# One loop behind one branch for further expert chunks, and a rearranged attention and convolution tail, in a hybrid decoder trunk

## What was changed

The branches of the four further chunks become one branch on whether there is any, with a loop over the chunks in it. What was fixed per chunk (the buffer of a piece, the count that a wait compares with) is worked out from the loop's register, and in a further chunk the buffers are counted from its own first piece. On VectorE the four convolution rows are added to one, and the four rows of squares as well, and TensorE multiplies each sum by ones once. The parts of the mix are made in another order on ScalarE and VectorE, and the first unit of the output projection takes the attention rows before the convolution rows.

```diff
@@ -551,20 +551,24 @@
 
             return raw_lo[u % RAW][:, :]
 
-        def slot(i, k):
-            return (PER_ITEM * i + k) % MOE_RAW
-
-        def landed(i, k):
-            return 16 * ((PER_ITEM * i + k) // MOE_RAW + 1)
+        def slot(i, k, further=False):
+            return k % MOE_RAW if further else (PER_ITEM * i + k) % MOE_RAW
+
+        def landed(i, k, further=False):
+            if not further:
+                return 16 * ((PER_ITEM * i + k) // MOE_RAW + 1)
+            s = k % MOE_RAW
+            before, each = len(range(s, NE * PER_ITEM, MOE_RAW)), len(range(s, PER_ITEM, MOE_RAW))
+            return nth(i, 16 * each, 16 * (before + k // MOE_RAW + 1 - NE * each))
 
         def item_of(b):
-            return 2 * b[0] if b[0] < NE // 2 else b[0] + NE // 2
-
-        def moe_hi(b, k):
-            return whi[(U_OUT_O + (PER_ITEM * b[0] + k) % MOE_HI) % HI]
-
-        def moe_lo(b, k):
-            return moe_raw_lo[slot(item_of(b), k)][:, :]
+            return 2 * b[0]
+
+        def moe_hi(b, k, further=False):
+            return whi[(U_OUT_O + (k if further else PER_ITEM * b[0] + k) % MOE_HI) % HI]
+
+        def moe_lo(b, k, further=False):
+            return moe_raw_lo[slot(2 * b[0], k, further)][:, :]
 
         def tile_of(rows, n):
...
@@ -652,7 +656,7 @@
             w_down = [a["moe_w_down"][0][:, sum(WIDTHS[0:s]):sum(WIDTHS[0:s + 1]), :]
                       .rearrange("e (q p j) m -> e q p j m", p=128, j=2) for s in range(STEPS)]
 
-            def load_expert(i, e, first=False):
+            def load_expert(i, e, first=False, further=False):
 
                 def load(k, src, kk):
                     if first and k < 6:
@@ -663,11 +667,13 @@
                         sp.wait_ge(unit_used, U_MOE - 1)
                     elif first and k < MOE_RAW:
                         sp.wait_ge(unit_used, U_MOE)
+                    elif further and k < MOE_RAW:
+                        sp.wait_ge(unit_used, nth(i, PER_ITEM, U_MOE))
                     else:
 
                         sp.wait_ge(unit_used, nth(i, PER_ITEM, U_MOE + k - MOE_RAW + 1))
-                    sp.dma_start(moe_raw[slot(i, k)][:, :].rearrange("p (k m) -> p k m", k=kk), src)\
-                        .then_inc(moe_full[slot(i, k)], 16)
+                    sp.dma_start(moe_raw[slot(i, k, further)][:, :].rearrange("p (k m) -> p k m", k=kk), src)\
+                        .then_inc(moe_full[slot(i, k, further)], 16)
 
                 for s in range(STEPS + 1):
                     if s < STEPS:
@@ -690,9 +696,9 @@
                 load_expert(n, expert_of(n))
             sp.wait_ge(head_ready, 2)
             extra = sp.value_load(head_i[0:1, 0:1], min_val=0, max_val=MAX_EXTRA)
-            for j in range(MAX_EXTRA):
-                with sp.If(extra > j):
-                    load_expert(NE + j, expert_of(NE + j))
+            with sp.If(extra > 0):
+                with sp.Fori(0, extra) as j:
+                    load_expert(j + NE, expert_of(j + NE), further=True)
             for n in range(4):
                 c, part = n // 2, slice(512 * (n % 2), 512 * (n % 2) + 512)
                 sp.wait_ge(acc_added, 4 * extra + (4 * NE - 3 + n))
...
@@ -899,17 +905,22 @@
                     act.wait_ge(ln_scaled, c + 1)
                     act.activation(uin[:, c], cacc[:, c], ACT.Identity, scale=half_ln[:, c:c + 1],
                                    bias=half_ln[:, CT + c:CT + c + 1]).then_inc(ln_out, 1)
+                def ln_high(c):
+                    act.wait_ge(ln_silu, c + 1)
+                    act.activation(mix_hi[:, c], uin[:, c], ACT.Copy).then_inc(ln_hi, 1)
+
+                high(0)
+                weights(3)
+                high(1)
                 for c in range(CT):
                     act.wait_ge(ln_out, c + 1)
                     act.activation(scr[:, c], uin[:, c], ACT.Tanh).then_inc(ln_tanh, 1)
-                weights(3)
-                for c in range(CT):
-                    act.wait_ge(ln_silu, c + 1)
-                    act.activation(mix_hi[:, c], uin[:, c], ACT.Copy).then_inc(ln_hi, 1)
-                high(0)
-                high(1)
                 high(2)
+                ln_high(0)
+                ln_high(1)
                 high(3)
+                ln_high(2)
+                ln_high(3)
                 act.preload_act_table_set("natural_log_exp_and_others")
 
             def gates(j):
...
@@ -971,22 +982,23 @@
                 for d in afters(u):
                     after(d)
 
-            def split_item_hi(b, k):
-
-                i = item_of(b)
-                act.wait_ge(moe_full[slot(i, k)], landed(i, k))
-                if b[0] == 0 and k < MOE_HI:
+            def split_item_hi(i, b, k, further=False):
+
+                act.wait_ge(moe_full[slot(i, k, further)], landed(i, k, further))
+                if further and k < MOE_HI:
+                    act.wait_ge(unit_used, nth(i, PER_ITEM, U_MOE))
+                elif k >= MOE_HI:
+                    act.wait_ge(unit_used, nth(i, PER_ITEM, U_MOE + k - MOE_HI + 1))
+                elif i == 0:
                     act.wait_ge(unit_used, U_OUT_O + k + 1)
-                elif k < MOE_HI:
+                else:
                     act.wait_ge(unit_used, U_MOE + PER_ITEM * (item_of((b[0] - 1, 0)) + 1) + k - MOE_HI + 1)
-                else:
-                    act.wait_ge(unit_used, U_MOE + PER_ITEM * i + k - MOE_HI + 1)
-                act.activation(moe_hi(b, k)[:, :], moe_raw[slot(i, k)][:, :], ACT.Copy).then_inc(hi_ready, 1)
+                act.activation(moe_hi(b, k, further)[:, :], moe_raw[slot(i, k, further)][:, :], ACT.Copy).then_inc(hi_ready, 1)
 
             for k in range(3):
                 if k == 2:
                     act.preload_act_table_set("sqrt_and_others")
-                split_item_hi((0, 0), k)
+                split_item_hi(0, (0, 0), k)
 
             def turned_copy(c, half):
...
@@ -1112,11 +1124,10 @@
             small(NE - 1, True)
             act.wait_ge(head_ready, 2)
             extra = act.value_load(head_i[0:1, 0:1], min_val=0, max_val=MAX_EXTRA)
-            for j in range(MAX_EXTRA):
-                with act.If(extra > j):
-                    if j == 0:
-                        xe_high(NE)
-                    large(NE + j, (NE // 2 + j, 0), False, False, whole=True)
+            with act.If(extra > 0):
+                xe_high(NE)
+                with act.Fori(NE, extra + NE) as i:
+                    large(i, (i, -NE // 2), False, False, whole=True)
 
 
...
@@ -1328,6 +1339,19 @@
                         dve.scalar_tensor_tensor(out=cacc[:, c], in0=P[:, 0, 0:T], scalar=-1.0 / CONV_CH,
                                                  in1=cacc[:, c], op0=ALU.mult, op1=ALU.add).then_inc(xc_ready, 1)
 
+                def conv_total():
+                    dve.wait_ge(conv_step, CONV_PE * CONV_W)
+                    dve.wait_ge(conv_copied, 2)
+                    dve.tensor_tensor(scr[:, 4:6], cacc[:, 0:2], cacc[:, 2:4], ALU.add).then_inc(cacc_added, 1)
+                    dve.wait_ge(cacc_added, 1)
+                    dve.tensor_tensor(scr[:, 6], scr[:, 4], scr[:, 5], ALU.add).then_inc(cacc_summed, 1)
+
+                def square_total():
+                    dve.wait_ge(xsq_ready, CT)
+                    dve.tensor_tensor(scr[:, 4:6], scr[:, 0:2], scr[:, 2:4], ALU.add).then_inc(xsq_added, 1)
+                    dve.wait_ge(xsq_added, 1)
+                    dve.tensor_tensor(scr[:, 7], scr[:, 4], scr[:, 5], ALU.add).then_inc(xsq_summed, 1)
+
                 masked(0)
                 masked(1)
                 conv_result(0)
@@ -1337,23 +1361,32 @@
                 softplus(1)
                 log_weights(0)
                 masked(3)
+                conv_total()
                 softplus(2)
                 log_weights(1)
                 centre()
                 softplus(3)
+                square_total()
                 log_weights(2)
                 dve.wait_ge(var_root, 1)
                 dve.wait_ge(xc_ready, CT)
                 for c in range(CT):
                     dve.tensor_tensor(cacc[:, c], cacc[:, c], rs[:, 0], ALU.mult).then_inc(ln_scaled, 1)
+                def ln_low(c):
+                    dve.wait_ge(ln_hi, c + 1)
+                    dve.tensor_tensor(mix_lo[:, c], uin[:, c], mix_hi[:, c].bitcast(F32), ALU.subtract).then_inc(ln_lo, 1)
+
                 log_weights(3)
+                attn_low(0)
+                attn_low(1)
                 for c in range(CT):
                     silu_row(c)
-                for c in range(CT):
-                    dve.wait_ge(ln_hi, c + 1)
-                    dve.tensor_tensor(mix_lo[:, c], uin[:, c], mix_hi[:, c].bitcast(F32), ALU.subtract).then_inc(ln_lo, 1)
-                for p in range(HEADS // 2):
-                    attn_low(p)
+                attn_low(2)
+                ln_low(0)
+                ln_low(1)
+                attn_low(3)
+                ln_low(2)
```

(61 more changed lines are left out.)

## What the kernel has to compute

```python
h = concatenate([meta, x])                       # 16 + 256 tokens of 1024
# even layer
hcat = rms_norm(h) @ w_in                        # conv_a, conv_gate, q, k, v
u = conv_a * sigmoid(conv_gate)                  # 512 channels
u = silu(layer_norm(causal_depthwise_conv(u)))   # width 31
o = stick_breaking(rms_norm(q), rms_norm(k), v)  # 8 heads x 64
h = h + concatenate([u, o]) @ w_out              # 1024 x 1024
h = h + swiglu(rms_norm(h))                      # 2688
# odd layer
h = h + rglru_mixer(h)                           # 1408 channels
h = h + moe_swiglu(rms_norm(h))                  # top 2 of 8 experts, 3584 each
return h[16:]
```

```python
mu = mean(x); xc = x - mu; var = mean(xc * xc)
y = xc * rsqrt(var + EPS) * g + b
```

## Where the time went without the edit

| | before |
|---|---|
| median of three runs | 1345.83 us |
| lowest and highest | 1345.68 to 1346.14 us |
| profiled execution, its own time | 1346.43 us |
| its span | 1344.6 us |
| TensorE busy | 1296.5 us, 96% of the span |
| VectorE busy | 797.0 us, 59% |
| ScalarE busy | 630.3 us, 47% |
| instructions | 17921 |
| granted TensorE clock, mean | 0.989 |
| moved by DMA | 427.59 MB |

### One profiled run, no edit

How to read it: one execution, slowest core, us unless ns; L and a number is a source line. 1 busy time by engine, 2 the same in 40 slices (tenths; PEclk the granted TensorE clock), 3 DMA queues, 4 the chain that set the end, 5 groups by cost and what they waited for, 6 DMA issues and landing times.

```text
span 1344.6 us, 17921 instructions
## 1 busy us (share of the span) xinstructions
PE 1296.5 (96%) x7449; PEld 977.2 (73%) x7449; DVE 797.0 (59%) x806; ACT 630.3 (47%) x560; POOL 6.0 (0%) x8
## 2 busy tenths in 40 slices
PE   8999999999999999999999999989999999999993
PEld 7979999999999787873468883357886346887340
DVE  7965665656799789951078871038883008885100
ACT  5457444343597566740067750047771017774000
POOL 0100000000000000000000000000000000000000
PEclk9999999999999999999999999999999999999997
DMA  8731555455364799999999999999999999999992
GB/s 279 225 126 53 164 164 170 144 191 182 114 212 157 300 413 406 375 323 405 409 409 412 409 410 413 407 412 412 409 411 413 412 407 410 414 409 409 412 410 106
DMA packets 151954, 427.59 MB, mean 318 GB/s; under 512 B 8753, under 2 KB 67761, under 8 KB 137521
## 3 DMA queue, kind: packets, MB, share of 16 engines
q1 hardware_dynamic: 151856, 426.26, 82.9%
HBM read 424.07 MB, written 1.05 MB: 316 GB/s over the span
## 4 chain that ended last, share of the span: by engine, by line
PE 83%; DMA 6%; DVE 5%; ACT 3%; SPq 2%; issue 1%; DVEq 0%; ACTq 0%
PE P L1767 59%; PE P L2215 12%; PE P L2239 3%; DMA raw<-in_moe_w_gate 3%; PE P L2101 2%; DMA spare_raw<-in_moe_w_down 2%; SPq L669 2%; DVE raw_lo L1513 1%; PE P L2157 1%; DVE over_gates_lo L1513 1%; PE P L1919 1%; ACT whi L984 1%; DVE raw_lo L1135 1%; PE P L1904 1%; ACT whi L735 1%
## 5 line engine op out<-in xcount | busy, mean ns | idle before, releaser
L1767 PE MATMUL P<-whi,xe_hi 128*128 128x512 f32 x504 | 194.3, 401 | 8.2 <-DVE raw_lo L1513 5.7
L1767 PE MATMUL P<-hn_hi,whi 128*128 128x272 f32 (+1 forms) x640 | 186.3, 291 | 3.0 <-DVE hn_lo L1159 1.9
L1767 PE MATMUL P<-hn_hi,raw_lo 128*128 128x272 f32 (+1 forms) x640 | 184.4, 288 | 0.0
L1767 PE MATMUL P<-hn_lo,whi 128*128 128x272 f32 (+1 forms) x640 | 184.1, 288 | 0.0
L1513 DVE TENSOR_TENSOR raw_lo<-raw,whi 128x2048 fp32r<-128x2048 f32 x73 | 165.8, 2288 | 20.5 <-ACT whi L984 20.2
L1767 PE MATMUL P<-whi,xe_lo 128*128 128x512 f32 x448 | 177.9, 397 | 0.0
L1135 DVE TENSOR_TENSOR raw_lo<-raw,whi 128x2048 fp32r<-128x2048 f32 (+4 forms) x71 | 147.9, 2102 | 38.5 <-ACT whi L735 38.3
L984 ACT ACTIVATE whi<-raw 128x2048 fp32r<-128x2048 f32 x73 | 139.8, 1917 | 47.5 <-PE P L1767 41.7
L1513 DVE TENSOR_TENSOR over_gates_lo<-over_gates_raw,whi 128x2048 fp32r<-128x2048 f32 x64 | 145.8, 2289 | 22.7 <-ACT whi L984 22.3
L984 ACT ACTIVATE whi<-over_gates_raw 128x2048 fp32r<-128x2048 f32 x64 | 122.6, 1917 | 52.4 <-PE P L1767 42.6
L1741 DVE TENSOR_TENSOR hb<-silu,P 128x512 f32<-128x512 f32 (+1 forms) x16 | 9.9, 621 | 217.4 <-PE P L2215 217.4
(11 more groups left out here) (304 smaller groups left out, 2072.4 us busy)
## 6 DMA issues: line engine op xcount, KB each, us to landing
raw<-in_moe_w_up SPq DMA_DIRECT2D x49, 1024.0 KB, 18.5
raw<-in_moe_w_gate SPq DMA_DIRECT2D x49, 1024.0 KB, 18.6
raw<-in_moe_w_down SPq DMA_DIRECT2D x49, 1024.0 KB, 16.4
over_gates_raw<-in_moe_w_gate SPq DMA_DIRECT2D x42, 1024.0 KB, 18.2
over_gates_raw<-in_moe_w_up SPq DMA_DIRECT2D x42, 1024.0 KB, 18.2
over_gates_raw<-in_moe_w_down SPq DMA_DIRECT2D x42, 1024.0 KB, 18.0
spare_raw<-in_moe_w_up SPq DMA_DIRECT2D x14, 1024.0 KB, 18.4
spare_raw<-in_moe_w_down SPq DMA_DIRECT2D x14, 1024.0 KB, 17.6
```

Source lines behind the costliest of these rows:

```text
L1767: last = pe.matmul(dst, lhs, rhs, start=start and n == 0, stop=stop and n == 2)
```

## Expected

The prediction took the end to be bound by SyncE's wait for TensorE's sequencer, which runs four far branches. It summed 1345.83 - 9.9 (branches) - 0.1 (attention stage) = 1335.8 us, within 1334.6 to 1337.4 us.

## Timing with the edit

New time over old: 0.9902, so faster.

The changed kernel takes 1332.2 us (median of four runs, 1331.79 to 1332.94), against 1345.76 us (median of four, 1344.23 to 1346.14) for the kernel before: a ratio of 0.9902, with a 95% interval of 0.9885 to 0.9919. The profiled execution took 1331.79 us with a span of 1330.0 us, 14.6 us shorter than the span before.

The account below looks back on a forecast made before the run.

Parts of the forecast that it names:

- main term: At the kernel's end: SyncE's 10.1 us wait for TensorE's sequencer goes, so the span ends with the store, 9.9 us less.
- One remaining jump: TensorE's end: one branch in place of four takes 5.0 us from 1325.0 us, done at about 1330 us, ahead of SyncE.
- strongest rival: TensorE's end: long branches fetch code ahead, one waits as long as four; about 1345.7 us; chance of the same time 0.04.
- The step that failed: Before SyncE's drain: the span ends with the store near 1334.7 us; expert-stage load traffic and products stay as they are.
- The end of the store: After the expert stage: the store ends the span near 1334.7 us, with SyncE drained at 1334.5 us before; no earlier landing counted.
- The last weight pieces: Expert stage: load traffic stays as it is, so no gain was counted here.
- attention part: Attention stage: 1.6 us leave TensorE, VectorE's additions take time; 0.1 us less counted, between 0.8 less and 0.6 more.
- the root of the variance: Attention stage on ScalarE: the root starting at 110.69 us comes forward by only 0.3 us.
- the new order of its work: Attention stage on ScalarE: the new order may cost 0.3 us again.

## Afterwards

### Why the prediction was right in its main term and missed its range

**The main cause of the measured 13.6 us is TensorE's far jumps.** No further chunk is taken, so in the kernel before each of the four branches on TensorE only jumps over the code of a chunk, and each jump took 3.95 to 5.16 us, from 1325.0 to 1344.3 us, while SyncE had drained at 1334.5 us. With one more branch around the four, on TensorE alone and with nothing else altered, the kernel took 1333.47 us against 1344.97 us, a ratio of 0.9911 (0.9896 to 0.9926). With one outer branch on the other three engines and TensorE's four kept, the ratio was 0.9997 (0.9988 to 1.0007). The prediction took the end to be SyncE's 10.1 us wait for TensorE's sequencer and put its removal at 9.9 us. The wait became 0.2 us, so this term held.

**One remaining jump costs what one cost before.** The prediction gave it 5.0 us and named as its strongest rival that the long branches are a fetch of the code ahead, for which the one branch would have to wait as long as the four. It took 3.48 us. The second half of the rival fell: one jump over all four bodies took 4.0 us, no more than a jump over one. Its first half, the fetch, fits the runs: four jumps over bodies of one instruction took 0.21 us each and brought the kernel to 1330.11 us. It is the far target that costs, not the comparison and not the distance. The Trainium skill, on the page Runtime: NRT & Kernel Launch, section Instruction fetch mechanics, says that a taken branch whose target lies outside the window of fetched pages makes the sequencer wait for a fetch by DMA. The traces agree: from 1315 us to the end one of the two queues for instructions moved 9 packets where TensorE had four far jumps, 3 where it had one, and 1 with near targets. The same section gives this as one reason to unroll in full where possible; here each unrolled body still stood behind a branch of its own, and those branches cost the time.

**The step that failed was to keep everything ahead of SyncE's drain as it was.** The prediction let the span end with the store, near 1334.7 us, which is the time at which SyncE had drained in the kernel before, and said that load traffic and the products of the expert stage stay as they are. Two terms of its sum were thereby put at zero:

- The end of the store. From the last products of the expert stage to SyncE's drain it takes 8.3 us in place of 10.3 us. It is 10.6 us where all engines kept their four far jumps and only the attention stage was changed, 8.8 us with one jump on TensorE and four on the others, 8.4 us with four on TensorE and one on the others, 9.0 us with the loop on all four engines and the attention stage of before, and 6.2 us with near targets only. So three far jumps fewer on each engine take off 1.4 to 2.3 us, and without the last one it is another 2 to 3 us shorter. It doesn't belong to TensorE alone, since either partial edit shortens it. That fetches of code and the store get in each other's way would fit, but no run shows how the far jumps act on the store. Each figure is from one execution.
- The last weight pieces. SyncE runs its branches ahead of the others, from 1300.4 to 1310.6 us, while the last pieces are on their way. TensorE's wait for the last two pieces was 2.0, 1.6 and 1.9 us in the three kernels with SyncE's four far jumps, and 0.7 us in all four without them. That is 0.9 to 1.3 us less; of it 0.7 us show in the changed kernel between the split of a weight piece with which the output projection begins and the last products (1202.6 us, against 1203.3 us). In the other kernels this stretch is 1203.3 us with SyncE's four far jumps and 1202.2 to 1202.8 us without. How SyncE's jumps hold the pieces up is not shown. It is small beside the scatter of the times: with one outer branch on every engine but TensorE, whose four jumps still set the end, no change of the time could be told.

By the traces these two terms come to 2.7 us, and with 0.4 us from the attention part (below) to 3.1 of the 3.6 us that lay between the forecast of 10.0 us and the measured 13.6 us.

**The attention part: mechanism right, size small and undercounted.** The prediction said that 1.6 us leave TensorE per product, but that VectorE's additions and the chain through ScalarE take most of it back, and counted 0.1 us less. The variance product fell from 2.10 to 0.72 us, and the chain gave 0.50 us from VectorE's first copy of a convolution result to the split that starts the loop of ScalarE and VectorE, in the changed kernel and in that with this part alone (31.73 and 31.74 us, against 32.23 and 32.24 us without it). ScalarE reached the root of the variance 0.49 us sooner counted from the copy (108.73 - 87.18 = 21.55 us, against 22.04 us), where 0.3 us was assumed, and the new order of its work cost nothing, where 0.3 us was allowed. With this part alone the time was a ratio of 0.9993 (0.9984 to 1.0002), so its gain is shown by the trace and not by the times.

**Some of the profiled 14.6 us doesn't come from the change.** 1.47 us lie ahead of anything that it touches. From 10.2 to 14.0 us TensorE's products with weights start 0.23 us apart in that one execution of the kernel before, and 0.13 us apart from 9.8 us on in the one of the kernel after, at a granted clock of 1.00 (2.4 GHz) in both. The kernels with edits only at the end of the program had the early start as well, by 0.7 to 1.4 us. That it is chance in the one execution of the kernel before is likely, but the kernel was profiled once only, and the cause stays open. The time of the kernel before was 1345.83 us as first measured, 1344.97 and 1344.36 us in later comparisons; with the branches in one loop and the attention stage of before the gain was 12.1 us. The range of 1334.6 to 1337.4 us gave room for 1.2 us on the low side, which was too little when the store, the last pieces and the attention part all came out on that side.

### What to carry to other kernels

Look past the last busy instruction: what a sequencer does there isn't counted as busy, and shows only as another engine's wait at the end line. Code that is seldom taken belongs behind one branch, whatever its length, because on TensorE each far jump costs 3.5 to 5.7 us here, and a jump over a few instructions 0.21 us. When such jumps go, transfers beside them may land sooner too, as the store did here by some 2 us, so the range has to leave room for it on the side of the gain.

### What the runs showed of the hardware

- A far jump took 3.48 to 5.75 us on TensorE's sequencer (15 far jumps in six kernels), the near one 0.21 us. On SyncE the records of its far branches show 0.05 us each, but they start 3.4 us apart (four from 1300.4 to 1310.6 us), so the time lies behind the record there; with near targets four start within 0.5 us. The Trainium skill, Advanced Engine Details and Errata, section Control Flow Timing, puts a comparison with a branch at about 108 ns; the near ones here were recorded at 45 ns on ScalarE and 208 ns on TensorE, so neither agrees, and the measurements decide.
- ScalarE's four far branches start 0.8 us apart (1324.3 to 1326.8 us), about a fourth of the distance of SyncE's. The cause of that was not tried.
